# Attention bias tables: exponentials taken once on distances, tables loaded as overlapping rows, near table read backwards

### What is the reference?

```python
# layer 0: Fourier mixer + differential attention; layer 1: gated mixer; each with a SwiGLU FFN
def one_block(args):                     # diff_attention, d = 64, 4 heads, two maps per head
    qi, bi = args
    qpos = bi * Q_BLOCK + jnp.arange(Q_BLOCK)
    bias = rel_table[t5_bucket(kpos[None, :] - qpos[:, None])]    # (Qb, S, H): only the distance matters
    logits = jnp.einsum('bqhjd,bkhjd->bhjqk', qi, k)
    p = jax.nn.softmax(logits + bias[None, :, None], axis=-1)
    a = p[:, :, 0] - lam * p[:, :, 1]
    return jnp.einsum('bhqk,bkhe->bqhe', a, v)
# t5_bucket is constant on either side from a distance of about 128 on
```

### What was edited?

The host passes, instead of the tables [128 x 4 x 1152] and [128 x 4 x 3 x 512], the bias of every distance that they hold, once (`wdist`, 4 x 4224 numbers over 128 partitions x 132 columns, and a 133rd column with the value to subtract). VectorE subtracts, ScalarE takes one exponential, SyncE stores it to device memory (`ew`) and `EB` and `EBo` are loaded from there with rows that overlap: row r begins one element after row r-1. As the distance falls with the query, the near table lies in `EB` in reverse, and VectorE reads it with a negative step (`EBr`). `EBo` is loaded in two parts, partition 0 and partitions 1 to 127. The exponentials between the softmaxes, and their semaphores, are gone. GpSimd's weight loads wait for the store.

```diff
+    wdist_d = din("wdist", [128, EW // 32 + 1])              # EW = 4224
+    ew_d = nc.dram_tensor("ew", [4 * EW], F32).ap()
+        EBr = EB[:, ::-1]
 # ScalarE, in front of group g == 3
                     nc.scalar.activation(out=lexp, in_=lsum, func=AF.Exp).then_inc(*lam_exp.up())
+                    act.wait_ge(*wdist_sub.at())
+                    nc.scalar.activation(out=wdist[:, 0:EW // 32], in_=wdist[:, 0:EW // 32], func=AF.Exp).then_inc(*ew_exp.up())
 # ScalarE, attention
-            def exp_tables(G):
-                h = ITERS[G // 32][0]
-                if G % 32 == 8 and G - 8 in HEAD_STARTS:
-                    act.wait_ge(*eb_in.at(G - 8))
-                    act.wait_ge(*vch.at("nbias"))
-                    nc.scalar.activation(out=EB, in_=EB, func=AF.Exp, bias=nbias[:, h:h + 1], scale=1.0).then_inc(*eb_exp.up(G - 8))
-                for i, use in enumerate(EBO_USES):
-                    before = EBO_USES[i - 1] if i else 0
-                    if G == max(before + 8, use - 8):
-                        ...
-                        nc.scalar.activation(out=EBo, in_=EBo, func=AF.Exp, bias=nbias[:, hu:hu + 1], scale=1.0).then_inc(*ebo_exp.up(use))
             for G in range(512):
-                exp_tables(G)
                 softmax(G)
 # VectorE, lam_terms
+                dve.wait_ge(*wdist_in.at())
+                V.tensor_scalar(out=wdist[:, 0:EW // 32], in0=wdist[:, 0:EW // 32], scalar1=wdist[:, EW // 32:EW // 32 + 1], scalar2=None, op0=ALU.subtract).then_inc(*wdist_sub.up())
-                    V.tensor_scalar(out=nbias[:, h:h + 1], ...)   # four of them, 1 column each
 # VectorE, bias_mul
-                    dve.wait_ge(*eb_exp.at(max(s for s in HEAD_STARTS if s <= G)))
-                    eb = EB[:, 512 - b[1]:1024 - b[1]]
+                    dve.wait_ge(*eb_in.at(max(s for s in HEAD_STARTS if s <= G)))
+                    eb = EBr[:, 512 - b[1]:1024 - b[1]]
                 else:
-                    dve.wait_ge(*ebo_exp.at(G))
+                    dve.wait_ge(*ebo_in.at(G))
                     eb = EBo
 # GpSimd
+            pool.wait_ge(*ew_out.at())
             raw_load(0)
 # SyncE
+            dma(out=wdist, in_=wdist_d).then_inc(*wdist_in.up16())
             load_x(6)
+            sp.wait_ge(*ew_exp.at())
+            dma(out=ew_d.rearrange("(p c) -> p c", p=128), in_=wdist[:, 0:EW // 32]).then_inc(*ew_out.up16())
             load_x(7)
+            def skewed(offset, rows_, n):
+                return bass.AP(ew_d.tensor, offset, [[1, rows_], [1, n]])
             def load_eb(G):
-                dma(out=EB, in_=wown_d[:, ITERS[G // 32][0], :]).then_inc(*eb_in.up16(G))
+                dma(out=EB, in_=skewed(ITERS[G // 32][0] * EW, 128, 1152)).then_inc(*eb_in.up16(G))
             def load_ebo(G):
-                dma(out=EBo, in_=woth_d[:, ITERS[G // 32][0], bias_of(G)[1], :]).then_inc(*ebo_in.up16(G))
+                ...
+                dma(out=EBo[0:1, :], in_=skewed(first, 1, 512)).then_inc(*ebo_in.up16(G))
+                dma(out=EBo[1:128, :], in_=skewed(at + 1, 127, 512)).then_inc(*ebo_in.up16(G))
             load_tab(0, 0)
+            sp.wait_ge(*ew_out.at())
             load_ebo(EBO_USES[0])
```

More of the change, by code:

```diff
@@ L99 @@
 STEP_OF = {it: 32 * i for i, it in enumerate(ITERS)}
+OWN_N, OTH_N = 1279, 639
+EW = 4224
 OTH_NEAR = {(16, 3): 0, (31, 3): 1, (16, 0): 2}
@@ L242, in build_pass @@
     jrev_d = din("jrev", [128, 128], BF16)
-    wown_d = din("wown", [128, 4, 1152])
-    woth_d = din("woth", [128, 4, 3, 512])
+    wdist_d = din("wdist", [128, EW // 32 + 1])
+    ew_d = nc.dram_tensor("ew", [4 * EW], F32).ap()
     bconst_d = din("bconst", [128, 12])
@@ L293, in build_pass @@
         ebo_in = count("ebo_in")
+        wdist_in = count("wdist_in")
+        ew_out = count("ew_out")
         res_in = [count("res%d_in" % t) for t in range(16)]
@@ L326, in build_pass @@
         o_copied = count("o_copied")
-        eb_exp = count("eb_exp")
-        ebo_exp = count("ebo_exp")
+        wdist_sub = count("wdist_sub")
+        ew_exp = count("ew_exp")
         side = count("side_item")
@@ L359, in build_pass @@
         lam_sb = view(204.5, [128, 256], F32)
-        nbias = small[:, 40:44]
         bconst = view(205.5, [128, 12], F32)
@@ L411, in build_pass @@
         EB = view(181.25, [128, 1152], F32)
+        EBr = EB[:, ::-1]
         EBo = view(185.75, [128, 512], F32)
+        wdist = view(207.5, [128, EW // 32 + 1], F32)
         a_t = view(187.75, [128, 512], BF16)
@@ L1009, in scalar @@
             take_z(7, 1)
-            def exp_tables(G):
-                h = ITERS[G // 32][0]
-                if G % 32 == 8 and G - 8 in HEAD_STARTS:
-                    act.wait_ge(*eb_in.at(G - 8))
-                    act.wait_ge(*vch.at("nbias"))
-                    nc.scalar.activation(out=EB, in_=EB, func=AF.Exp, bias=nbias[:, h:h + 1], scale=1.0).then_inc(*eb_exp.up(G - 8))
-                for i, use in enumerate(EBO_USES):
-                    before = EBO_USES[i - 1] if i else 0
-                    if G == max(before + 8, use - 8):
-                        hu = ITERS[use // 32][0]
-                        act.wait_ge(*ebo_in.at(use))
-                        act.wait_ge(*vch.at("nbias"))
-                        nc.scalar.activation(out=EBo, in_=EBo, func=AF.Exp, bias=nbias[:, hu:hu + 1], scale=1.0).then_inc(*ebo_exp.up(use))
             def softmax(G):
@@ L1041, in softmax @@
                     col = 3 * h + b[1]
-                    act.wait_ge(*vch.at("nbias"))
+                    act.wait_ge(*vch.at("bias_cols"))
                     act.wait_ge(*logits.at(G))
@@ L1244, in lam_terms @@
                 for h in range(4):
-                    V.tensor_scalar(out=bconst[:, 3 * h:3 * h + 2], in0=bconst[:, 3 * h:3 * h + 2], scalar1=bconst[:, 3 * h + 2:3 * h + 3], scalar2=None, op0=ALU.subtract)
-                    V.tensor_scalar(out=nbias[:, h:h + 1], in0=bconst[:, 3 * h + 2:3 * h + 3], scalar1=-1.0, scalar2=None, op0=ALU.mult).then_inc(*vch.up("nbias"))
+                    V.tensor_scalar(out=bconst[:, 3 * h:3 * h + 2], in0=bconst[:, 3 * h:3 * h + 2], scalar1=bconst[:, 3 * h + 2:3 * h + 3], scalar2=None, op0=ALU.subtract).then_inc(*vch.up("bias_cols"))
                 V.scalar_tensor_tensor(out=junkD[:, 0:64], in0=lam_sb[:, 0:64], scalar=1.0, in1=lam_sb[:, 64:128], op0=ALU.mult, op1=ALU.mult, accum_out=lsum[:, 0:1])
@@ L1796, in load_tab @@
                 dma(out=tabs[w], in_=dft_d[c, w].rearrange("(a p) n -> p a n", p=128)).then_inc(*tab_in[w].up16(c))
+            def skewed(offset, rows_, n):
+                return bass.AP(ew_d.tensor, offset, [[1, rows_], [1, n]])
             def load_eb(G):
-                dma(out=EB, in_=wown_d[:, ITERS[G // 32][0], :]).then_inc(*eb_in.up16(G))
+                dma(out=EB, in_=skewed(ITERS[G // 32][0] * EW, 128, 1152)).then_inc(*eb_in.up16(G))
             def load_ebo(G):
-                dma(out=EBo, in_=woth_d[:, ITERS[G // 32][0], bias_of(G)[1], :]).then_inc(*ebo_in.up16(G))
+                h, o_ = ITERS[G // 32][0], bias_of(G)[1]
+                at = h * EW + OWN_N + o_ * OTH_N
+                first = {0: h * EW + OWN_N + 3 * OTH_N, 1: at, 2: h * EW + OWN_N + 3 * OTH_N + 512}[o_]
+                dma(out=EBo[0:1, :], in_=skewed(first, 1, 512)).then_inc(*ebo_in.up16(G))
+                dma(out=EBo[1:128, :], in_=skewed(at + 1, 127, 512)).then_inc(*ebo_in.up16(G))
             def load_wf(fi):
@@ L2013, in _prepare @@
         shared["w2_%d" % l] = np.ascontiguousarray(g("ffn_w2")[l])
-    p = np.arange(128)[:, None]
-    j = np.arange(1152)[None, :]
-    qf = np.arange(512)[None, :]
     per_half = []
@@ L2020, in _prepare @@
             _CONST_CACHE[hf] = _const_tables(hf)
[L2021 to L2026, removed]
+        i1, i2 = np.arange(OWN_N), np.arange(OTH_N)
+        over, at0 = (4096, 2048) if hf == 0 else (0, -2048)
+        dist = np.concatenate([i1 - 639] + [over - o_ - qc_ * 512 - i2 for o_, qc_ in ((0, 3), (1920, 3), (0, 0))]
+                              + [at0 - qc_ * 512 - np.arange(512) for qc_ in (3, 0)] + [np.zeros(EW, np.int64)])[:EW]
+        wdist = np.zeros((128, EW // 32 + 1), f32)
+        wdist[:, :-1] = rel_table[_t5_bucket(dist)].T.reshape(128, EW // 32)
+        wdist[:, -1] = np.repeat(rel_table[31 if hf == 0 else 15], 32)
         bc = np.zeros((128, 12), f32)
@@ L2031, in _prepare @@
             bc[:, 3 * h + 2] = rel_table[31 if hf == 0 else 15, h]
-        per_half.append(dict(wown=wown, woth=woth, bconst=bc, **_CONST_CACHE[hf]))
+        per_half.append(dict(wdist=wdist, bconst=bc, **_CONST_CACHE[hf]))
     in_maps = []
```

### What did one profiled run look like?

How to read it: one execution, slowest core, us unless ns; L and a number is a source line. 1 busy time by engine, 2 the same in 40 slices (tenths; PEclk the granted TensorE clock), 3 DMA queues, 4 the chain that set the end, 5 groups by cost and what they waited for, 6 DMA issues and landing times.

```text
span 1870.7 us, 36310 instructions; the slowest of 8 cores (1859.2 to 1870.7 us)
## 1 busy us (share of the span) xinstructions
PE 1772.1 (95%) x12527; PEld 971.6 (52%) x12527; DVE 1069.5 (57%) x2300; ACT 1046.1 (56%) x1479; POOL 222.2 (12%) x304
## 2 busy tenths in 40 slices
PE   5898999999999998999999999999999999999995
PEld 4675555576655665644444444444444444444442
DVE  4774566666666778775542655323537554265575
ACT  3564878888878888844520445046764452044411
POOL 0001233332333330011001000020000000000000
PEclk8999999999999999999999999999999999999997
DMA  9625786766889871359674343642004444034232
GB/s 208 172 79 79 174 187 140 145 124 131 202 175 238 206 166 48 104 115 211 183 205 65 124 158 99 133 75 50 13 20 161 158 158 152 1 118 158 102 143 88
DMA packets 126435, 246.43 MB, mean 132 GB/s; under 512 B 13872, under 2 KB 87856, under 8 KB 125488
## 3 DMA queue, kind: packets, MB, share of 16 engines
q0 software_dynamic: 85216, 86.53, 25.9%
q1 hardware_dynamic: 40896, 157.31, 25.1%
q10 hardware_dynamic: 144, 0.26, 0.0%
HBM read 241.44 MB, written 60.29 MB: 161 GB/s over the span
## 4 chain that ended last, share of the span: by engine, by line
PE 76%; DVE 7%; issue 6%; DMA 5%; ACT 5%; DVEq 0%; POOL 0%; ACTq 0%; SPq 0%; POOLq 0%
PE psum L785 27%; PE psum L831 12%; PE psum L660 9%; PE psum L643 6%; PE psum L869 3%; PE psum L842 3%; PE psum L850 3%; DMA wcs<-arena 2%; ACT arena L1044 2%; PE psum L713 2%; PE psum L705 1%; PE psum L514 1%; PE psum L699 1%; PE psum L709 1%; ACT arena L1033 1%
## 5 line engine op out<-in xcount | busy, mean ns | idle before, releaser
L785 PE MATMUL psum<-arena 128*128 128x512 bf16 x2464 | 534.9, 379 | 3.1 <-DVE arena L1381 1.4
L785 PEld LDWEIGHTS psum<-arena 128*128 128x128 bf16 x2464 | 239.9, 98 | 295.5 <-issue 9.9
L660 PE MATMUL psum<-arena 128*128 128x129 bf16 x4096 | 315.2, 221 | 9.0 <-DVE arena L1350 8.0
L660 PEld LDWEIGHTS psum<-arena 128*128 128x128 bf16 x4096 | 252.0, 98 | 108.2 <-issue 77.8
L831 PE MATMUL psum<-arena 128*128 128x512 bf16 x1408 | 308.0, 379 | 0.0
L1539 DVE TENSOR_TENSOR arena<-psum,arena 128x512 f32<-128x512 f32 x264 | 180.7, 688 | 210.5 <-ACT arena L1070 163.7
L1039 ACT ACTIVATE arena<-psum 128x1024 bf16<-128x1024 f32 x244 | 243.9, 1022 | 68.4 <-PE psum L644 60.2
L1070 ACT COPY arena<-psum 128x512 f32<-128x512 f32 x264 | 152.1, 581 | 170.8 <-PE psum L785 170.4
L831 PEld LDWEIGHTS psum<-arena 128*128 128x128 bf16 x1408 | 136.9, 98 | 161.2
L643 PE MATMUL psum<-arena 64*128 64x512 bf16 x512 | 176.6, 381 | 26.3 <-ACT arena L1044 10.1
L1044 ACT ACTIVATE arena<-psum,arena 128x1024 bf16<-128x1024 f32 x168 | 181.3, 1112 | 32.5 <-PE psum L644 26.7
(11 more groups left out here) (169 smaller groups left out, 1897.1 us busy)
## 6 DMA issues: line engine op xcount, KB each, us to landing
arena<-wcs SPq DMA_DIRECT2D x88, 896.0 KB, 6.3
wcs<-arena POOLq DMA_DIRECT2D x132, 256.0 KB, 6.1
arena<-x SPq DMA_DIRECT2D x48, 512.0 KB, 5.9
arena<-w POOLq DMA_DIRECT2D x44, 512.0 KB, 7.0
w2s<-w POOLq DMA_DIRECT2D x44, 256.0 KB, 11.2
arena<-dft SPq DMA_DIRECT2D x8, 1024.0 KB, 7.9
out<-arena SPq DMA_DIRECT2D x15, 512.0 KB, 2.6
arena<-w2s SPq DMA_DIRECT2D x4, 1792.0 KB, 10.4
```

What stands on the lines that cost most here:

```text
L660: i = mm(psum[:, c0:c0 + 129], lhsT=Pb[G % 4][:, idx * 128:(idx + 1) * 128], rhs=Vp[h // 2][:, kt, h % 2, 0:129], start=(pos == 0 and idx ...
L785: i = mm(bank(b), lhsT=left[:, kk, :], rhs=right[:, kk, :], start=(first and kk == 0), stop=(kk == 3), skip_group_check=True)
```

### What were the times without the change?

| | before |
|---|---|
| median of 3 runs (lowest) | 1872.36 us (1869.74) |
| the profiled execution's own time; its span on the slowest core | 1871.79; 1870.7 us |
| busy share of the span: PE, DVE, ACT, POOL | 95%, 57%, 56%, 12% |
| L1033 (exp to `Tn`), ACT | x100, 102.0 us, 1020 ns each |
| L1350 (multiply by the table), DVE | x100, 122.3 us, 1223 ns each |
| L1039, L1044 (the other softmaxes), ACT | x244 at 1022 ns, x168 at 1112 ns |
| chain that ended last, by engine | PE 76%, DVE 7%, issue 6%, DMA 5%, ACT 5% |

### What happened to the run time?

Slower: a run takes 1.8% more time than it did.

The changed kernel took 1910.54 us (median of 6 runs), the kernel before 1884.65 us (median of 6, those run beside it included). The ratio is 1.0177, 95% interval 1.0123 to 1.0231. Some executions are disturbed, with a lower granted clock and a longer time on some cores: the medians hold them, the ratios leave the worst out, and the mean core spans in the table behind experiment 6 count only executions in which every core was granted 0.98 or more. So the kernel is slower, by 1.8%, where 1861.7 us was forecast; whether it is more than 2% slower the interval leaves open. The profiled execution took 1910.7 us (span 1909.6 us on core 0).

The account below looks back on a forecast made before the run. Attention was taken as bound by TensorE, busy nearly all of it, with ScalarE close behind and its late softmaxes leaving TensorE waiting. The gain was to reach the end: 1872.4 - 10.7 = 1861.7 us, 80% range 1855 to 1871.

Parts of the forecast that it names:

- what is added lies off the path or is tiny: Added subtraction and exponential near 83 us, small store and split table loads in attention were given no cost.
- a smaller loss, by overlapping or uneven loads arriving late: Table loads in attention might arrive late; the loss was to stay within 2%, with no separate chance given.
- The gain of 10.7 us: In attention, removing twenty exponentials, 18.5 us of ScalarE, was to save 58% of that time, 10.7 us.
- The share of 58%: At a near-table exponential in attention, 0.72 us was lost to a 1.25 us instruction; applied to all twenty.
- Loads early enough, so free: Both attention tables load many steps ahead and need only be there at the multiply; no cost was added.
- The strongest way to slower: VectorE's backwards read makes 88 of 100 attention multiplies take 2.45 us, adding 54 us: 1915 us, chance about 4%.

Follow-up runs that it names:

- experiment 6: The kernel before without its twenty table exponentials, both tables read as overlapping rows in the same number and size of transfers: 1876.10 us, ratio 1.0008.

### Why was the prediction wrong?

**The main cause.** The kernel got 1.8% slower because the second part of the split load of the table `EBo`, partitions 1 to 127, ran at 23 to 27 GB/s for about 11 us, where the undivided load of 128 rows had run at up to 377 GB/s and landed in 2.6 us. The transfer went through one DMA engine of 16: the packets took 11.5 us of engine time in all, about as long as the transfer itself. The load itself was nearly never late for its own reader (VectorE waited 1.8 us for tables in all, on the slowest core). It was late for others: the background stores of weight blocks go over the same engines. One took 18.4 us, where the median had been 6.1 us, and the last 5 us of it passed with the time of 1.1 engines of 16 in use, GpSimd's own packets among them. VectorE, in program order, waited 46.9 us for them instead of 3.0 us (slowest core), and TensorE behind it. Attention (from the first to the last logit matmul, mean of the cores) grew from 629.5 to 664.0 us; some 27 us of that are TensorE's waits, and 8 us its longer matmuls at a granted clock of 0.97 instead of 1.00. Cutting the 127 rows into 15 and 112 in the changed kernel gave 1875.7 us, a ratio of 1.0004 to before instead of 1.0177; cutting the load of the kernel before into 1 and 127 rows, with nothing else changed, gave 1937.6 us, ratio 1.031.

**The step that failed** is "what is added lies off the path or is tiny: ... a split into two of each 256 KB load of the other table". It weighed the transfer by its bytes and asked only whether its own reader would find it in time. It asked neither how 127 rows spread over the DMA engines nor who shares them. The sentence that "a smaller loss, by overlapping or uneven loads arriving late, stays within 2%" named the right transfers, but as late for their own reader, and no term of the sum stood for it. The profile before had the warning: the DMA engines were 80% busy from 166 to 330 us and 90% from 490 to 650 us, and the chain of waits already went through the weight stores, so those had no slack to give there (start us, length us):

```profile
510.20 6.42 DMA wcs<-arena
519.17 14.08 DMA wcs<-arena
...
607.05 9.94 DMA wcs<-arena
619.32 8.67 DMA wcs<-arena
```

**The gain of 10.7 us**, expected from taking twenty exponentials off ScalarE, was a mechanism rightly seen and a term about twice too large. With the twenty exponentials left out of the kernel before and its loads left as they were, attention fell by 8.0 us in the profiled execution, the mean span of the cores by 5.9 us, and the time by about 5 us (ratio 0.9973, 0.9931 to 1.0015). TensorE's wait for the near softmaxes went from 9.1 us to 1.6 us. The share of 58% that each exponential was to cost came from the chain at one of the eight longer ones and stood for all twenty.

**Loads early enough, so free**: the step that the tables' loads cost nothing as long as they land before they are read missed a second time. With the 127 rows cut into 15 and 112, or the whole table loaded by one transfer of 128 rows, the changed kernel took 1875.7 and 1875.9 us (ratios 1.0004 and 0.9997): no gain. The reason is the address pattern. Without the exponentials and with separate rows, the mean span of the cores (standard error of these differences 0.7 to 1.0 us) was 5.9 us below that of the kernel before (5.4 us with the table `EBo` in three transfers). When the same kernel read its tables as rows that start one element apart, in the same number and size of transfers, it was 0.6 us above (time 1876.1 us instead of 1870.0, attention 630.1 us instead of 621.5). The changed kernel with one transfer was 1.0 us above, so the time shows nothing that the store or the backwards read would have to explain. Attention in its one profiled execution was 6.1 us longer still, which stays open. Whether it is the common addresses or the odd starts of the rows was not tried. The Trainium skill, "DMA: Bandwidth & Descriptors", section "How a descriptor splits into AXI transactions", says that the first transaction of a descriptor that does not start at a multiple of 256 bytes begins at the boundary below, and that the unused bytes in front are fetched too; no run here separates that from the overlap.

**The strongest way to slower**, a backwards read at half rate, did not happen: the multiply took 1222 ns against 1223. It had been priced at 1915 us; that the measured 1910.5 us lies near this is chance.

### What carries over to other kernels?

Before a load is cut, look at how many rows each piece has: a piece of 127 ran at up to 27 GB/s, where 128 rows had reached 377, and pieces of 1, 15 and 112 rows together still reached 246. Where a background stream shares the DMA engines and some engine waits for its landings in program order, ask of every transfer what it does to that stream, not only whether its own reader gets it in time. A table that is built once and read many times pays its address pattern at every read: 15 us less on ScalarE were worth about 5 us, and rows that overlap took them back.

### What did the runs show of the hardware?

- A load of 127 rows of 2 KB ran at 23 to 27 GB/s, with 11.5 us of engine time in about 11 us; one of 128 rows at up to 377 GB/s.
- A two-source float32 multiply on VectorE with one operand read in steps of -1 took 1222 ns, as with steps of 1 (1223 ns).
- One load of rows that start 4 bytes apart cost nothing more while the DMA engines were otherwise idle (576 KB landed in 3.7 us, one with separate rows in 3.9 us), but the median landing over attention was 7.3 us against 6.1 us, and the mean core span 6.5 us longer.
